# One inference step of a hybrid decoder: seven-product output projections, sliding-window rows in 4 KB pieces, and another order of the decode jobs

## The chip, the cores and the metric

The kernel runs on one core of one Trainium2 chip. The metric is the device time of the program in microseconds (us), the median of three runs. Everything is float32.

## The reference

One layer computes, for 512 prompt tokens and 8 decode sequences with one new token each (520 columns in all):

```python
xn = rmsnorm(x); qa, kvc, kvs, kvw, gn, ga, qd, kvd, krp, gb, ma, mb = split(xn @ w_in)
o_a  = g0 * compressed + g1 * selected(top 16 blocks of 64) + g2 * sliding(512)   # NSA, 8 heads, 2 KV heads
o_lat = softmax(q_lat @ c.T + q_pe @ kr.T) @ c                                    # MLA on latents, 8 heads
o_b  = o_lat @ w_kv_up[..., MLA_NOPE:]
pa = (o_a * silu(ga)) @ w_proj_a            # 512 -> 1024
pb = (o_b * silu(gb)) @ w_proj_b            # 512 -> 1024
h  = sigmoid(ma) * pa + sigmoid(mb) * pb    # ma, mb: 1024 -> 1024 of xn
y  = x + rmsnorm(h @ w_out)
```

A decode sequence has 4096 cached tokens: 32 pages of 128, found through a page table. Per page the latent branch reads the latents (stored twice, plain and transposed: 256 KB) and the rotary keys; the sliding branch reads 512 cached rows per sequence, the selected branch 16 blocks of 64 rows per sequence and KV head. The kernel also returns the new cache rows.

## The kernel before, in words

**First part (to about 204 us of the profile).** The input projection of all tokens, the pooling of the compressed cache, and the preparation of queries, keys and values.

**Middle part (204 to 528 us).** A loop over steps `d` (0 to 49). Each step does a fixed share of the prompt's attention: scores of two units (`scores`, L1064), transposes of the exponentials (`transposes`, L1072) and outputs of the step two earlier (`outputs`, L1085). Steps 0 to 15 are the latent branch, 16 to 47 the selected and sliding ones; in steps 16 to 47 the width of a unit goes through 128, 256, 384 and 512 columns, two steps each. Between these the decode work is laid out by tables written by hand:

- A *latent job* is 8 pages, 2 MB (2.1 million bytes). A *latent pair* is two jobs that share a softmax; there are 16 pairs, jobs 0 to 31. `latent_pair(p2, d, d2)` puts the scores of the two jobs (L1165, the second also L1169 for the rotary keys) into steps `d` and `d2` and their outputs (L1180) into step `d2 + 1`. The softmax between is transposed in L1209.
- A *cached job* is also 2 MB: two for the sliding window (W0, W1: four sequences each) and four for the selected blocks (S0 to S3). `cached(g, d)` puts the key transposes (`dec_keys`, L1132) into the end of step `d`, the scores (L1142) into `d + 1` (and `d + 2` for the selected ones), the outputs (L1151) one step later.
- 16 *gate halves* (`gate_half`, L1196) are put into steps by `G_at`; the products use the input `X2`, which VectorE scales from step `X2_FIRST` on, `X2_PER` pieces per step.

All 38 jobs of the middle part go through four slots of 2 MB (three of `ring`, and `XG`), in the order of the list `LOADS`. A slot is free for the next job once the outputs of the job in it are done (`slot_free`). The latent and window jobs, the gate weights (1 MB each) and `X2` (2 MB) are issued by SP, strictly in the order of its program (L601 to L642); the gathers of selected blocks and rotary keys by GpSimd.

Before, the pairs stand in steps (0,1), (3,4), (6,7), (9,10), (12,13); then six groups of four steps, each a pair and a cached job (pairs at 15, 19, ..., 35, keys at 16, 20, ..., 36); then five pairs at 39 to 48.

**Last part (528 us to the end).** For each quarter `q` of the 1024 channels: tiles mb, ma (gates, 1024 deep) and pb, pa (projections, 512 deep), two tiles of 128 channels each; then the output projection `wo` (L1391), five token tiles. A pair of gate tiles is computed by `gate_pair` with seven block products where a plain product has eight: the stationary 128x128 blocks, four deep, and the moving half rows of 260 columns are combined by VectorE into sums s1 to s4 and t1 to t4, and the products p1, p6, p5, p7, p2, p3, p4 (L1346) are added by VectorE (L2344) in banks 0 to 3. The first mb pair is plain (L1378). The pa and pb tiles are plain products (L1383), and VectorE gates each half row from PSUM (L2393) and adds (L2396). Joins of the decode results (`JOIN_AFTER`) are laid between the products of the first quarter.

## Time and profile before

| what | us |
|---|---|
| median of 3 runs (lowest, highest) | 755.15 (754.85, 757.24) |
| the profiled execution's own time | 758.71 |
| span of the profiled execution | 756.9 |
| TensorE busy | 702.4 (93%) |
| VectorE, ScalarE, GpSimd busy | 405.6, 209.9, 123.8 |
| mean granted TensorE clock | 0.973 of full |
| DMA moved | 170.27 MB, mean 225 GB/s |

The span runs from the first to the last instruction of the profiled execution. Busy time is that of the engine's own instructions; the wait for a semaphore is idle time, and the profile names what ended it. Granted clock is the clock that TensorE was allowed, 1.0 being 2.4 GHz.

### The profile page before, as it was taken

The page shows a single profiled execution, that of the slowest core. Times are in us where ns is not written, and L with a number is a line of the kernel's source. Part 1 is how long each engine was busy: PE and PEld are TensorE (multiplying, and loading weights), DVE is VectorE, ACT ScalarE, POOL GpSimd, SP SyncE. Part 2 cuts the span into 40 slices and gives each one's busy share as a digit, 9 for nine tenths or more (in the row PEclk, how much of TensorE's full clock was granted, in tenths as well). Part 3 has the DMA queues.
Part 4 walks back from the last instruction along what each step waited for, and adds up shares of the span by engine and source line. Part 5 has one row for each costly group of instructions (what it writes and reads, how often), then busy time and mean ns, then how long its engine had stood idle before and what let it go on. Part 6 is the DMA issues. An engine that isn't in the chain of part 4 may idle for free.

```text
span 756.9 us, 14328 instructions
## 1 busy us (share of the span) xinstructions
PE 702.4 (93%) x5335; PEld 456.8 (60%) x5335; DVE 405.6 (54%) x1158; ACT 209.9 (28%) x570; POOL 123.8 (16%) x130
## 2 busy tenths in 40 slices
PE   6999999999989976889998999879999999999996
PEld 2444444546555654566675666547878888886452
DVE  2196998579366656654464554542644343422144
ACT  0502216553244434333334442321100101010111
POOL 0343440221041321221303202320000000000000
PEclk9999999999899999889999999989999999999998
DMA  9999995933489999966665785996210303017011
GB/s 341 411 392 418 420 419 204 365 160 94 165 279 331 333 373 317 350 227 223 233 239 178 283 280 179 347 319 251 105 56 0 112 1 111 1 56 307 29 47 39
DMA packets 60438, 170.27 MB, mean 225 GB/s; under 512 B 7537, under 2 KB 11786, under 8 KB 53586
## 3 DMA queue, kind: packets, MB, share of 16 engines
q1 hardware_dynamic: 50424, 120.68, 44.7%
q0 software_dynamic: 9600, 48.38, 16.1%
q8 instruction: 43, 0.70, 0.4%
q10 hardware_dynamic: 346, 0.29, 0.1%
q14 instruction: 25, 0.20, 0.1%
HBM read 164.99 MB, written 8.52 MB: 229 GB/s over the span
## 4 chain that ended last, share of the span: by engine, by line
PE 75%; DMA 10%; SPq 5%; issue 5%; DVE 3%; ACT 2%; another core or an unknown queue 1%; DVEq 0%; ACTq 0%
PE bank L1346 11%; PE bank L1383 7%; PE bank L1391 7%; PE bank L799 7%; PE bank L1196 6%; PE bank L1180 4%; PE bank L1085 4%; DMA W<-w_attn 3%; PE bank L1064 3%; PE bank L958 3%; PE bank L1165 3%; PE bank L1072 2%; DMA projP<-x 2%; PE bank L1132 2%; DMA ring<-latent 2%
## 5 line engine op out<-in xcount | busy, mean ns | idle before, releaser
L799 PE MATMUL bank<-W,XG 128*128 128x494 f32 x256 | 112.4, 587 | 7.8 <-DMA W<-w_attn 7.8
L663 POOL DMA_INDIRECT KRR<-krT,idxi x64 | 61.5, 962 | 225.2 <-PE bank L1169 210.4
L799 PEld LDWEIGHTS bank<-W,XG 128*128 128x128 f32 x256 | 47.6, 193 | 58.7 <-issue 49.1
L1412 ACT ACTIVATE projP<-bank 128x128 f32<-128x128 f32 (+5 forms) x79 | 30.9, 392 | 116.4 <-PE bank L1346 49.6
L1412 ACT ACTIVATE W<-bank 128x512 f32<-128x512 f32 (+2 forms) x68 | 39.6, 582 | 76.2 <-PE bank L1132 17.9
L1196 PE MATMUL bank<-W 128*128 128x260 f32 x256 | 60.4, 389 | 0.0
L1594 ACT ACTIVATE projP<-bank,projP 128x128 f32<-128x128 f32 (+3 forms) x96 | 49.8, 525 | 29.4 <-DVE projP L2063 28.6
L2344 DVE TENSOR_TENSOR projP<-projP,bank 128x260 f32<-128x260 f32 x49 | 20.2, 424 | 65.3 <-PE bank L1346 65.3
L2063 DVE CUSTOM_DVE_ANT_0 bank<-bank,maskb 128x128 f32<-128x128 f32 (+3 forms) x96 | 45.7, 508 | 15.2 <-PE bank L1064 7.3
L1196 PEld LDWEIGHTS bank<-W 128*128 128x128 f32 x256 | 47.3, 190 | 10.4 <-issue 3.2
L663 POOL DMA_INDIRECT ring<-cmp,idxi x32 | 38.7, 1210 | 71.2 <-DVE VV L1774 50.1
L1391 PE MATMUL bank<-ring,W 128*128 128x512 f32 x112 | 49.5, 593 | 0.0
L1064 PE MATMUL bank<-W 64*128 64x128 f32 (+7 forms) x192 | 46.5, 470 | 1.7 <-issue 1.1
L1774 DVE TENSOR_TENSOR VV<-ring 128x1024 f32<-128x1024 f32 x32 | 39.1, 1222 | 7.3 <-DMA ring<-cmp,idxi 5.4
L1072 PE MATMUL bank<-cst,projP 128*128 128x128 f32 x240 | 37.2, 282 | 3.1 <-issue 1.4
L1346 PE MATMUL bank<-ring 128*128 128x260 f32 x168 | 38.2, 383 | 0.0
L1391 PEld LDWEIGHTS bank<-ring,W 128*128 128x128 f32 x112 | 21.2, 190 | 26.1 <-issue 25.8
L1165 PE MATMUL bank<-ring,projP 128*32 128x128 f32 x800 | 28.5, 278 | 9.0 <-DMA ring<-latent 7.2
L1072 PEld LDWEIGHTS bank<-cst,projP 128*128 128x128 f32 x240 | 27.5, 142 | 12.5 <-issue 6.7
L1346 PEld LDWEIGHTS bank<-ring 128*128 128x128 f32 x168 | 31.8, 190 | 5.3 <-issue 0.4
L1180 PE MATMUL bank<-ring,projP 128*32 128x256 f32 x400 | 29.2, 418 | 3.7 <-issue 2.9
L1165 PEld LDWEIGHTS bank<-ring,projP 128*32 128x32 f32 x800 | 20.9, 110 | 18.6 <-issue 18.0
(389 smaller groups left out, 1099.0 us busy)
## 6 DMA issues: line engine op xcount, KB each, us to landing
ring<-latent SPq DMA_DIRECT2D x200, 256.0 KB
XG<-latent SPq DMA_DIRECT2D x56, 256.0 KB
W<-w_gate SPq DMA_DIRECT2D x12, 1024.0 KB, 4.7
W<-w_attn SPq DMA_DIRECT2D x16, 494.0 KB, 10.8
ring<-w_out SPq DMA_DIRECT2D x2, 2048.0 KB
o_win<-win SPq DMA_DIRECT2D x1, 4088.0 KB
W<-xT SPq DMA_DIRECT2D x1, 2080.0 KB, 13.2
projP<-x SPq DMA_DIRECT2D x1, 2048.0 KB
```

Of the source, the lines that this page charges most:

```text
L663: pool.indirect_dma_start(out=dst, out_offset=None, in_=src, in_offset=bass.IndirectOffsetOnAxis(ap=idxi[:, col:col + 1], axis=0)).then_in ...
L799: mm = pe.matmul(bank[2 * (u % 2) + n][:, 0:GW], XG[:, k * TOK + tl * P:k * TOK + (tl + 1) * P], w_part(half, k, n), start=(k == 0), stop= ...
L1064: pe.matmul(bank[x % 2][:, 0:width], q, kk, start=True, stop=True).then_inc(S["s"], 1)
L1072: mm = pe.transpose(pt_bank(u)[:, kb * P:(kb + 1) * P], Pb[u % 4][:, kb * P:(kb + 1) * P], ident)
L1165: pe.matmul(bank[5][32 * j:32 * j + 32, 0:P], latent_q(b, ck, 2 * i2 + q2), page(m, j, q2, 256 + ck * P, 256 + (ck + 1) * P), start=(i2 == ...
L1180: mm = pe.matmul(bank[7][32 * j:32 * j + 32, 0:256], latent_p(j, 2 * i2 + q2), page(m, j, q2, 0, 256), start=(i2 == 0 and q2 == 0), stop=( ...
L1196: mm = pe.matmul(bank[6][:, 0:HALF], gate_w[g % 2][:, at:at + P], X2[:, k * TOK + hf * HALF:k * TOK + (hf + 1) * HALF], start=(k == 0), st ...
L1346: mm = pe.matmul(bank[n][:, 0:HALF], stationary(a, kk), moving(b, kk), start=(kk == 0), stop=(kk == 3))
L1383: mm = pe.matmul(bk[:, 0:HALF], job(job_of[kind](x))[:, at + k * 512 + (x % 4) * P:at + k * 512 + (x % 4 + 1) * P], o[:, k * TOK + hf * HA ...
L1391: mm = pe.matmul(bk[:, :], h_[k][:, x * P:(x + 1) * P], w, start=(k == 0), stop=(k == KM - 1))
L1412: return act.activation(dst, src, ACT.Copy, scale=scale)
L1594: act.activation(Pb[u % 4][:, 0:w], bank[u % 2][:, 0:w], ACT.Exp, bias=NMp[:, u:u + 1], scale=-1.0, accum_out=RSp[:, u:u + 1]).then_inc(S[ ...
```

## The change

**The decode order.** Four latent pairs stand in front, four steps apart; then six groups of a pair and a cached job, the first three 3 steps apart and the others 4; then six latent pairs, two steps apart. SP's order and the step of each gather follow.

```diff
-        LOADS = [J_MLA + m for m in range(12)] + [J_WIN, J_MLA + 12, J_MLA + 13, J_WIN + 1, J_MLA + 14, J_MLA + 15]
+        LOADS = [J_MLA + m for m in range(10)] + [J_WIN, J_MLA + 10, J_MLA + 11, J_WIN + 1, J_MLA + 12, J_MLA + 13]
         for r in range(4):
-            LOADS += [J_SLC + r, J_MLA + 16 + 2 * r, J_MLA + 17 + 2 * r]
-        LOADS += [J_MLA + m for m in range(24, 32)]
+            LOADS += [J_SLC + r, J_MLA + 14 + 2 * r, J_MLA + 15 + 2 * r]
+        LOADS += [J_MLA + m for m in range(22, 32)]
-        for p2, (d, d2) in enumerate(((0, 1), (3, 4), (6, 7), (9, 10), (12, 13))):
-            latent_pair(p2, d, d2)
-        for g in range(6):
-            latent_pair(5 + g, 15 + 4 * g, 16 + 4 * g)
-            cached(g, 16 + 4 * g)
-        for p2, d in ((11, 39), (12, 41), (13, 43), (14, 45), (15, 47)):
+        for p2, d in enumerate((0, 4, 8, 12)):
             latent_pair(p2, d, d + 1)
-        G_at = {d: i for i, d in enumerate((23, 25, 26, 27, 29, 30, 31, 33, 34, 35, 37, 38, 41, 43, 48, 49))}
+        for g, d in enumerate((15, 18, 21, 25, 29, 33)):
+            latent_pair(4 + g, d, d + 1)
+            cached(g, d + 1)
+        for p2, d in enumerate((37, 39, 41, 43, 45, 47)):
+            latent_pair(10 + p2, d, d + 1)
+        G_at = {d: i for i, d in enumerate((23, 24, 25, 27, 28, 29, 31, 32, 33, 35, 36, 38, 41, 43, 48, 49))}
-        X2_FIRST, X2_PER = 18, 3
+        X2_FIRST, X2_PER = 21, 6
...
-            for m in range(3, 12):
+            for m in range(3, 10):
                 latents(m)
             windows(0)
-            latents(12)
+            latents(10)
+            latents(11)
+            windows(1)
             sp.wait_ge(S["s"], 32)
             sp.dma_start(X2, t["xT"]).then_inc(S["x2_in"], 16)
-            latents(13)
-            windows(1)
             sp.wait_ge(S["o_ps"], 16)
             gate(0)
             gate(1)
-            for m in range(14, 19):
+            for m in range(12, 17):
                 latents(m)
             gate(2)
-            for m in range(19, 22):
+            for m in range(17, 20):
                 latents(m)
             gate(3)
-            for m in range(22, 25):
+            for m in range(20, 24):
                 latents(m)
             gate(4)
-            for m in range(25, 30):
+            for m in range(24, 30):
                 latents(m)
```

**The window rows.** A partition now takes four neighbouring rows of a sequence (4 KB in one run) where it took four rows 128 apart (1 KB each). The order of keys within a softmax changes, not its result.

```diff
-                    sp.dma_start(dst, t["win"][4 * r + j].rearrange("(r p) c -> p r c", p=P)).then_inc(S[slot_sem(n)], 16)
+                    sp.dma_start(dst, t["win"][4 * r + j].rearrange("(p r) c -> p r c", p=P)).then_inc(S[slot_sem(n)], 16)
```

**The projections.** The pb and pa tiles are computed in pairs by the seven products too, blocks two deep, in banks 4 to 7. The order within a quarter is pb, pb, pa, pa.

```diff
-            tail += [(kind, c) for c in (2 * q, 2 * q + 1) for kind in ("pb", "pa")]
+            tail += [(kind, c) for kind in ("pb", "pa") for c in (2 * q, 2 * q + 1)]
-            def gate_pair(v, g):
+            def pair(v, kind):
+                gates = v in GATE_PAIRS
+                inner = 4 if gates else 2
+                src = X2 if gates else OA if kind == "pa" else OB
...
                 for i, name in enumerate(PRODUCTS):
                     if i < 4:
+                        bank_free(pe, v, PRODUCT_BANK[name])
                     if name == "p6":
+                        if gates:
+                            pe.wait_ge(S["gate_sums"], GATE_PAIRS.index(v) + 1)
+                        else:
+                            pe.wait_ge(S["proj_sums"], 2 * tail[v][1] // 2 + (2 if kind == "pa" else 1))
+                            pe.wait_ge(S["o_sums"], 2 if kind == "pa" else 1)
...
-                    for kk in range(4):
+                    for kk in range(inner):
```

VectorE forms the sums of the weights (four operations of 128x256 per projection pair, `proj_sums`), the sums of the moving rows (four operations of 128x520 for OB and four for OA, once, `output_sums`), adds the seven products of each projection pair, and gates 520 columns at a time:

```diff
+            def gate_outputs(v):
+                for r in range(2):
+                    dve.wait_ge(S["z_by_act"], act_at[tile_no["ma" if kind == "pa" else "mb", x + r]])
+                    dve.wait_ge(S["z_by_dve"], dve_at[v, "c21" if r else "c12"])
+                    out = pa_t[r] if kind == "pa" else h_[x + r]
+                    mark(dve.scalar_tensor_tensor(out, gate, 1.0, out, ALU.add, ALU.mult))
+                if kind == "pa":
+                    settle()
+                    for r in range(2):
+                        dve.tensor_tensor(h_[x + r], h_[x + r], pa_t[r], ALU.add).then_inc(S["h"], 1)
...
+            for q in range(4):
+                if q:
+                    add_p6(mb); gate_sums(2 * q); add_p5_p7(mb); add_p2_p3(mb); add_p4(mb)
+                add_p6(ma)
+                join("lat") if q == 0
+                proj_sums("pb", q)
+                add_p5_p7(ma)
+                join("turn") if q == 0
+                proj_sums("pa", q)
+                gate_sums(2 * q + 1) if 0 < q < 3
+                add_p2_p3(ma)
+                join("obd"), output_sums("pb") if q == 0
+                add_p4(ma)
+                add_p6(pb)
+                output_sums("pa") if q == 0
+                add_p5_p7(pb); add_p2_p3(pb); add_p4(pb); gate_outputs(pb)
+                add_p6(pa); add_p5_p7(pa); add_p2_p3(pa)
+                gate_sums(1) if q == 0
+                add_p4(pa); gate_outputs(pa)
```

(The last block is drawn together: one line stands for a call, or a call under the condition beside it.) ScalarE copies the first product of each projection pair and waits for VectorE's last read of the buffer, and `wo` waits for `h` once per channel tile.

## Rows read from the trace of the kernel before

**Rows 1.** Busy time by stage: us, busy of each engine, TensorE clock, DMA share, GB/s.

```profile
203.70:273.30 69.60, 62.69 (x921) 41.39 (x921) 46.59 (x176) 27.74 (x95) 18.94 (x20) 1.00 0.94 321
273.30:320.90 47.60, 35.44 (x423) 23.93 (x423) 28.41 (x100) 18.14 (x56) 11.49 (x12) 0.89 0.97 343
320.90:432.60 111.70, 104.29 (x1140) 74.23 (x1139) 60.30 (x217) 42.03 (x128) 25.00 (x27) 0.97 0.66 235
432.60:528.40 95.80, 84.80 (x1000) 57.66 (x1000) 42.90 (x151) 27.95 (x90) 16.85 (x18) 0.95 0.77 272
561.60:691.20 129.60, 129.60 (x593) 112.36 (x592) 52.07 (x113) 12.81 (x31) 0.00 (x0) 1.00 0.22 81
```

**Rows 2.** The chain that ended last: start, us, what; one quarter of the last part.

```profile
561.64 14.03 PE bank L1383 x64
575.67 24.55 PE bank L1346 x112
```

**Rows 3.** TensorE in order of time, steps 13 to 20: start, us, instruction, count, idle before.

```profile
260.52 1.08 PE L1165 MATMUL bank<-ring,projP 128*32 128x128 f32 x32
266.76 1.93 PE L1180 MATMUL bank<-ring,projP 128*32 128x256 f32 x32 [1.60 <-issue]
279.31 2.82 PE L1132 MATMUL bank<-cst,ring 128*128 128x128 f32 x12 [3.44 <-issue]
297.91 1.08 PE L1165 MATMUL bank<-ring,projP 128*32 128x128 f32 x32 [0.82 <-DMA ring<-latent]
304.33 2.82 PE L1132 MATMUL bank<-cst,XG 128*128 128x128 f32 x12 [4.53 <-DMA XG<-win]
```

**Rows 4.** Short stretches, columns as in rows 1.

```profile
243.50:273.50 30.00, 27.54 (x371) 17.80 (x371) 20.71 (x78) 12.69 (x43) 7.56 (x8) 1.00 0.99 333
300.00:310.00 10.00, 5.67 (x25) 4.72 (x25) 3.37 (x9) 2.79 (x8) 3.29 (x4) 0.66 1.04 384
680.00:684.00 4.00, 4.00 (x20) 3.45 (x20) 1.28 (x3) 0.00 (x0) 0.00 (x0) 1.00 1.00 426
```

**Rows 5.** TensorE in order of time, keys of S0, steps 24 and 25.

```profile
331.19 1.54 PE L1132 MATMUL bank<-cst,ring 128*128 128x128 f32 x12
334.14 0.66 PE L1072 MATMUL bank<-cst,projP 128*128 128x128 f32 x4 [0.97 <-issue]
334.64 0.60 PE L1132 MATMUL bank<-cst,ring 128*128 128x128 f32 x4
337.21 0.45 PE L1209 MATMUL bank<-cst,W 128*128 128x128 f32 x1 [1.54 <-ACT W L1412]
```

**Rows 6.** TensorE in order of time, steps 39 to 47: latent scores; starts of steps 39, 41.

```profile
450.52 1.13 PE L1064 MATMUL bank<-W 64*128 64x512 f32 x4
459.30 0.49 PE L1064 MATMUL bank<-W 64*128 64x128 f32 x4
463.27 0.69 PE L1165 MATMUL bank<-ring,projP 128*32 128x128 f32 x5 [1.00 <-issue]
477.42 1.08 PE L1165 MATMUL bank<-ring,projP 128*32 128x128 f32 x32 [1.69 <-DMA ring<-latent]
506.75 1.39 PE L1165 MATMUL bank<-ring,projP 128*32 128x128 f32 x32 [2.77 <-DMA ring<-latent]
```

**Rows 7.** SP's queue in order of time: first of the latent jobs issued after step 41's outputs.

```profile
467.91 17.83 SPq L578 DMA_DIRECT2D ring<-latent  x24
```

**Rows 8.** Groups of VectorE's instructions, 560 to 757 us: count, busy us, mean ns.

```profile
L2344 DVE TENSOR_TENSOR projP<-projP,bank 128x260 f32<-128x260 f32 x43 | 17.7, 424 | 56.7 <-PE bank L1346 56.7
L2332 DVE TENSOR_TENSOR ring<-W,ring 128x512 f32<-128x512 f32 x6 | 4.2, 692 | 0.2
```

**Rows 9.** VectorE in order of time, 540 to 580 us: the end of the last join.

```profile
559.74 0.19 DVE L2292 TENSOR_TENSOR OB<-OB,bank 128x32 f32<-128x32 f32 x1 [0.54 <-PE bank L1306]
```

**Rows 10.** All engines in order of time: the load of w_out and the first wo product.

```profile
677.40 0.80 SPq L581 DMA_DIRECT2D ring<-w_out  x2
691.23 3.17 PE L1391 MATMUL bank<-ring,W 128*128 128x512 f32 x7
```

More of the change, by code:

```diff
@@ L421, in build @@
         last_tile = {J_P0: tile_no["pa", 3], J_P1: tile_no["pa", 7]}
-        PAIRED = [v for v, (kind, x) in enumerate(ztiles) if kind in ("ma", "mb") and x % 2 == 0 and v]
+        PAIRED = [v for v, (kind, x) in enumerate(ztiles) if kind != "wo" and x % 2 == 0 and v]
+        GATE_PAIRS = [v for v in PAIRED if ztiles[v][0] in ("ma", "mb")]
+        OWNER, in_banks = {}, {}
+        for v in range(0, len(ztiles), 2):
+            base = 4 if ztiles[v][0] in ("pa", "pb") else 0
+            OWNER[v], in_banks[base] = in_banks.get(base), v
         PRODUCTS = ("p1", "p6", "p5", "p7", "p2", "p3", "p4")
@@ L2331, in gate_sums @@
                 settle()
-                dve.tensor_tensor(s_("s4"), a12, s_("s2"), ALU.subtract).then_inc(S["gate_sums"], 1)
-            def pair_sums(v, kind, x):
-                dst = tanh_a if kind == "ma" else tanh_b
-                c11, c12, c21, c22 = dst[0][:, 0:HALF], dst[0][:, HALF:TOK], dst[1][:, 0:HALF], dst[1][:, HALF:TOK]
-                def joined(i):
-                    if (v, i) in JOIN_AFTER:
-                        join(JOIN_AFTER[v, i])
-                def add(out, a, product):
-                    return dve.tensor_tensor(out, a, bank[PRODUCT_BANK[product]][:, 0:HALF], ALU.add).then_inc(S["z_by_dve"], 1)
+                return dve.tensor_tensor(s_("s4"), a12, s_("s2"), ALU.subtract)
@@ L2346, in pair_sums, with add, add_p6 @@
+            def add(v, out, a, product):
+                dve.wait_ge(S["z_ps"], product_at[v, product])
+                dve.tensor_tensor(out, a, pair_bank(v, product)[:, 0:HALF], ALU.add).then_inc(S["z_by_dve"], 1)
+            def add_p6(v):
                 dve.wait_ge(S["z_by_act"], act_at[v, "p1"])
```

271 lines of the change are left out of this document (159 added, 112 removed).

## The prediction

> **What bounds the kernel now.** I read the stages first: the borders in [rows 1] are the starts of steps 0, 16, 23 and 37 of the middle part and, at 528.4, of the last part. TensorE is the engine to follow everywhere. In the last part it never rests: 129.6 of 129.6 us in the four quarters. In the middle part it rests 6.9 us in steps 0 to 15, 12.2 in 16 to 22, 7.4 in 23 to 36 and 11.0 in 37 to 49. The DMA column says which of these are transfers: share 0.94 and 0.97 up to step 23, then 0.66, then 0.77. Then the chain [rows 2], which in the last part is nothing but TensorE: a quarter is 14.03 us of plain projections and 24.55 us of seven-product gates. Then TensorE in order of time [rows 3, 5, 6] for the single waits: for the window rows (3.44 and 4.53 us), for the copies of transposed keys (0.97 and 1.54), and at the end for latents (1.0, 1.69, 2.77). So a change must either take TensorE work away in the last part or rearrange the transfers so that fewer steps wait.
>
> **Projections: work removed.** A gate pair is 7 products of 4 blocks; two of them are 56 matmuls in 24.55 us, 0.438 us each [rows 2]. The plain projections of a quarter are 2 kinds x 2 tiles x 2 halves x 4 blocks = 32 matmuls in 14.03 us, again 0.438. After the change they are 2 pairs x 7 products x 2 blocks = 28. Per quarter 4 x 0.438 = 1.75 us, over four quarters **-7.0 us**, all on the path, since TensorE is busy without a break there.
>
> **Projections: what VectorE gets.** An add of 260 columns is 0.42 us, an operation of 512 columns 0.69 [rows 8]. A 520-column operation isn't in the trace: between 0.69 and two of 260, 0.85; I take 0.70. The 256-column sums lie between 0.42 (260 columns) and half of 0.69; I take 0.42. Per quarter: 28 adds (11.9), gate sums 8 x 0.69 (5.5), projection sums 8 x 0.42 (3.4), gating and adding 6 x 0.70 (4.2): 25 us in a quarter of 36.8. It fits, but it works in order. From the second quarter on the tightest place is the second product group: p3 of a projection pair starts 5 x 0.877 = 4.4 us after the pair does, and needs VectorE's add of p6. Ahead of that add stands at most the gating of the pair before, 1.4 us, which ends 2.3 us into the pair: no wait. gate_sums (2.8 us) stands between adds of a gate pair, whose products last 1.75 us each; p4 waits for the add of p5, which ends some 7.5 us into the pair, and p4 starts at 10.5: hidden. In the first quarter it isn't hidden. The last join ends at 559.93 [rows 9]; only then can OB's sums be formed, 4 x 0.70 + 0.2, ready at 562.9. The pb pair starts at 561.64 [rows 2], its p6 wants them at 562.5: 0.6 us late. Then OA's sums (3.0 us) stand ahead of the adds of p5 and p7: p4 waits 0.6, and pa's first product, whose bank p2 must leave, 0.4. **+1.6 us**; from 0 (the sums hidden by a late join anyway) to 5 (a wait of that size in every quarter's first pair).
>
> **The load of w_out** starts with the end of the last ma pair and had 691.23 - 677.40 = 13.8 us [rows 10]; now 12.3. It is 4.19 MB: at 426 GB/s [rows 4] 9.8 us, and with about 2 us around it 11.9. Cost 0, or 1 if that slack is misread.
>
> **Window rows in 4 KB.** W1 landed 6.4 us after the latent job issued ahead of it (304.33 - 297.91, rows 3): 2.1 MB at 328 GB/s in 1 KB rows. Latents in 2 KB rows go at 333, large rows at 426 [rows 4]. Nothing shows 4 KB in the middle part: between 328 and 426; I take 420, so 5.0 us, 1.4 us less twice. It counts only inside the transfer-bound stretch below. The Trainium skill ("DMA: Bandwidth & Descriptors", Specifications) gives 512 B as the least transfer for line rate; by that the 4 KB rows would bring nothing and the sum below would be 2.8 us longer. The trace leans against it: 328 and 426 both lie above 512 B.
>
> **The order, front.** Steps 0 to 13 lose one pair: two scores of 1.08 with the rotary part, its transposes and outputs of 1.93 [rows 3], about 4.5 us that comes back at the end. The steps themselves shrink no further, since they rest only 6.9 us. But a slot is refilled only when a pair's outputs are done, and pairs now stand four steps apart: 4 x (69.6 - 4.5)/16 = 16.3 us [rows 1] against 4.46 MB (two jobs and keys) at 333 GB/s = 13.4. Three times 2.9 us, about 2 us before step 3, and 2 us from step 14 to 17: 13 us in which nothing is loaded. What must have landed before the keys of S0 (end of step 22): jobs 3 to 13, W0, W1, S0 (14 x 2.1), X2 and two gate loads (4.2), rotary keys 1.8: 35.4 MB. At 333 GB/s 106.3 us; less 2 x 1.4 for the windows and 2.7 for X2 and gates at 426; plus the 13 us; plus 1.5 for the last landing: 203.7 + 114.5 = 318.2 to 319. Keys of S0 and the rest of step 22: 3.5 us and, after such a wait, half clock: 1.5 more (the keys of W1 took 2.82 us after their wait, those of S0 1.54, rows 3, 5). Step 23 starts at **324**, against 320.9: **+3.1**. By then both kernels have done the same work within 0.1 us (one cached job's keys, 2.0 us, against one pair's outputs, 1.9). So the window waits (3.44, 4.53) go, and waits for jobs 11 to 13 and S0 in steps 19 to 22 take their place. Bounds: 319 (all at 380) to 328 (gaps add up).
>
> **The order, middle.** From step 23 on three key stages are left where there were four. One costs 0.97 + 1.54 = 2.5 us of waiting [rows 5]: **-2.5**, from -0.5 (the new places have other widths) to -2.5. Leads of three steps at 8 us cover two jobs of 13 us; no new wait.
>
> **The order, end.** Six pairs, two steps apart, from 37. A pair's slots are free after the step that follows it: for jobs 24 and 25 now at the end of 39, before after 37 and 39. From release to landing takes 477.42 - 467.91 = 9.5 us [rows 6, 7]. Steps 39 and 40 need 459.30 - 450.52 = 8.8 us of work [rows 6]; job 24 lands 3.5 + 9.5 = 13.0 after step 39 starts and is wanted at 9.4: 3.6 to 4 us of waiting, less the 1.7 us that the same scores lost in any case (1.00 and smaller gaps, rows 6): **+2.2**, from 0 to 8 (every later pair a bit later as well). The gate halves in 41 and 43 cover the next two.
>
> **Sum.** -7.0 + 1.6 + 3.1 - 2.5 + 2.2 = **-2.6 us** on a profiled execution of 758.71 (span 756.9), which lies 3.6 above the median. On the median of 755.15: **752.5 us**. This kernel's runs can't tell less than 0.3%, 2.3 us, from no change.
>
> **Rivals.**
>
> *The order pays (0.24).* For it: only 0.66 of DMA is used from 23 to 36, and 384 GB/s was reached amid gates and windows [rows 4]; at that rate S0 lands 5 us earlier, and fewer, later pairs in front leave the early steps less crowded. Against it: the gaps. Middle part 3 us shorter: 755.15 - 5.4 - 3 = 746.8.
>
> *The debt of loads at the end and before step 23 (slower, 0.26).* One mechanism: slots are released in pairs and too late, so TensorE waits at half clock. Place: steps 19 to 22 and 39 to 48. Price: step 23 at 328 (+7), waits of 2 more us at each of the three last pairs (+6 with the first), no gain at the keys: middle part +11, 755.15 - 5.4 + 11 = 760.8. It decides from +7.7 in the middle part on. For it: latents were waited for at 1.69 and 2.77 us with five pairs already, share 0.77 with waits. The clock belongs to it: granted 0.66 in the stretch that holds the wait of 4.53 us [rows 3, 4]. The Trainium skill ("TensorE: Matmul & The Clock Gate", HAM oscillation — how this bites in real kernels) says that transfer waits bring the engine back at half clock again and again; the row agrees.
>
> *VectorE bounds the projections (0.10).* Each pair of products waits for its adds, 0.9 us in eight pairs: 7 us, the gain is gone: 755.15 + 2.8 = 758.
>
> **How the numbers follow.** The forecast has 0.40 with its own range of 748.5 to 756.5 (unknown costs of 1 to 5 us each way). Faster by over 0.3% (under 752.9): 0.22 of it and 0.23 of the first rival: 0.45. Within: 0.17 of it, 0.01, 0.04 and 0.04 of the others: 0.26. Slower: 0.29. The range 744.5 to 761.5 leaves out a tenth on each side.
>
> **What would show it.** Projection products of two blocks at 0.44 us a matmul, 12.3 us a quarter; a gap of about 0.6 us before p6 of the first pb pair and none in later quarters. No wait before the keys of W0; waits for `latent` in steps 19, 21, 22, and step 23 starting at 324. A wait of some 4 us in step 41. The last part starting at about 531. I am wrong on the front if step 23 starts before 320 or after 328, and on the whole if the middle part moves by more than 6 us either way.

## The result, and the profile after

The changed kernel takes 759.56 us (median of 42 runs, 756.14 to 766.96). The kernel before, run beside it on the same chip, takes 756.09 (42 runs, 748.33 to 763.77). The ratio of the two is 1.0057 with a 95% interval of 1.0040 to 1.0075: the change costs 4.3 us. I had forecast 752.5, a small gain. The profiled execution has a span of 760.3 us against 756.9, at a mean granted clock of 0.965 against 0.973.

The stages first, with the columns of [rows 1] and the same borders in terms of steps (0, 16, 23 and 37 of the middle part, then the last part to its end). Profile of the changed kernel, busy time by stage:

```profile
202.50:265.50 63.00, 59.44 (x818) 38.58 (x818) 45.87 (x173) 26.72 (x92) 15.12 (x16) 1.00 0.82 285
265.50:328.50 63.00, 38.53 (x511) 26.16 (x510) 27.66 (x98) 19.73 (x60) 15.41 (x16) 0.86 0.88 327
328.50:441.10 112.60, 107.53 (x1155) 75.49 (x1154) 63.02 (x228) 44.20 (x134) 22.76 (x24) 0.98 0.66 228
441.10:534.60 93.50, 80.56 (x1003) 55.92 (x1003) 41.52 (x144) 25.11 (x84) 19.19 (x20) 0.91 0.83 286
534.60:760.30 225.70, 216.00 (x1042) 159.78 (x1040) 123.88 (x291) 28.31 (x75) 0.00 (x0) 0.99 0.20 73
```

| stage | before [rows 1] | after | difference | forecast |
|---|---|---|---|---|
| step 0 to step 23 | 117.2 | 126.0 | +8.8 | +3.1 |
| step 23 to the last part | 207.5 | 206.1 | -1.4 | -0.3 |
| last part | 228.5 | 225.7 | -2.8 | -5.4 |
| together | 553.2 | 557.8 | +4.6 | -2.6 |

(228.5 is the span of 756.9 less 528.4.) The loss lies ahead of step 23. Steps 16 to 22 took 47.6 us and now take 63.0, and TensorE's work in them grew by only 3 us: it rests 24.5 us there, where it rested 12.2. From step 0 to step 23 together its busy time is the same in both kernels (98.1 and 98.0 us), so the 8.8 us are rest alone: 19.1 us before, 28.0 after. The DMA share fell from 0.94 to 0.82 in the steps before, and from 0.97 to 0.88 in these.

TensorE in order of time shows the waits one by one (start, us, instruction, count, idle before and what ended it). The changed kernel from step 16 on:

```profile
269.70 1.53 PE L1176 MATMUL bank<-cst,ring 128*128 128x128 f32 x12 [1.70 <-DMA ring<-win]
288.02 1.94 PE L1209 MATMUL bank<-ring,projP 128*32 128x128 f32 x32 [4.82 <-DMA ring<-latent]
293.02 1.53 PE L1176 MATMUL bank<-cst,ring 128*128 128x128 f32 x12 [2.01 <-DMA ring<-win]
314.59 1.94 PE L1209 MATMUL bank<-ring,projP 128*32 128x128 f32 x32 [11.78 <-DMA ring<-latent]
324.10 1.53 PE L1176 MATMUL bank<-cst,ring 128*128 128x128 f32 x12
328.52 1.13 PE L1108 MATMUL bank<-W 64*128 64x512 f32 x4
467.63 1.93 PE L1209 MATMUL bank<-ring,projP 128*32 128x128 f32 x32 [4.22 <-DMA ring<-latent]
```

In [rows 3] the waits of this region were 3.44 and 4.53 us, for windows. Now they are 1.70 and 2.01 for windows, and 4.82 and 11.78 for latent jobs 11 and 12. The keys of S0 (324.10) follow without a wait: they had been figured as the last landing, and were not. After the wait of 11.78 us it is 13.9 us until step 23 starts at 328.52. In these TensorE works at half clock for the first 4.1 us, and rests another 2.7 for results of VectorE. The same stretches, columns as in [rows 1]:

```profile
272.00:282.00 10.00, 9.05 (x146) 5.56 (x143) 5.81 (x25) 4.81 (x16) 0.19 (x1) 1.00 0.48 158
282.00:292.00 10.00, 4.20 (x58) 2.74 (x50) 2.91 (x14) 1.94 (x8) 1.02 (x2) 0.83 1.03 385
292.00:302.00 10.00, 8.44 (x81) 4.83 (x81) 5.87 (x18) 4.82 (x13) 3.17 (x4) 1.00 0.99 405
302.00:312.00 10.00, 0.81 (x6) 0.42 (x4) 2.47 (x9) 1.72 (x5) 3.35 (x4) 0.65 1.04 396
312.00:322.00 10.00, 7.41 (x122) 5.51 (x122) 2.62 (x9) 0.49 (x1) 0.00 (x0) 0.66 0.75 268
314.59:318.73 4.14, 4.14 (x64) 3.34 (x68) 0.00 (x0) 0.00 (x0) 0.00 (x0) 0.50 0.91 334
```

First the transfers have nothing to do (share 0.48, 158 GB/s from 272 to 282), then TensorE has nothing to do (0.81 of 10 us from 302 to 312) while 396 GB/s move. SP's queue tells why (start, us, DMAs issued):

```profile
278.12 4.37 SPq L622 DMA_DIRECT2D ring<-latent  x8
282.54 1.90 SPq L609 DMA_DIRECT2D ring<-win  x4
284.49 1.54 SPq L655 DMA_DIRECT2D W<-xT  x1
286.07 0.93 SPq L634 DMA_DIRECT2D W<-w_gate  x2
287.78 11.74 SPq L622 DMA_DIRECT2D ring<-latent  x8
```

Job 11 goes out only at 278.12, when the outputs of step 17 have freed its slot. Behind it in order stand W1, X2 (2.1 MB), two gate weights (2.1 MB) and only then job 12, which is wanted sooner than X2 and the gates. The packets of job 12 run from 301.8 us on, and they are not alone: S0's gather, issued by GpSimd from 301.59 on, moves its 2.1 MB at the same time. The DMA queues from 302.0 to 314.5 (queue, packets, MB, share of the 16 engines):

```profile
q1 hardware_dynamic: 1527, 2.85, 60.7%
q0 software_dynamic: 576, 2.10, 42.7%
```

So job 12 took 12.6 us from its first packet to its landing, where job 11 had taken 8.8. By the semaphore events of the trace, job 12 and S0 have both landed at 314.5, and job 13 lands last, at 320.7, just ahead of its scores at 320.95. So two landings are late here: without any wait for job 12, the scores of job 13 could have started only 0.2 us sooner.

### The profile page after: what moved, and what is told of

It reads as the page before. It is cut to its first block, busy times and chain, and to the rows that moved or that the text cites. A ratio compares the mean times of both kernels' runs of the same rounds, so it can differ in the third digit from the quotient of the medians.

```text
span 760.3 us, 14386 instructions
## 1 busy us (share of the span) xinstructions
PE 695.5 (91%) x5303; PEld 449.0 (59%) x5303; DVE 439.4 (58%) x1230; ACT 212.1 (28%) x578; POOL 123.3 (16%) x130
## 4 chain that ended last, share of the span: by engine, by line
PE 78%; DMA 7%; SPq 5%; DVE 4%; issue 4%; another core or an unknown queue 1%; ACT 0%; DVEq 0%; ACTq 0%
PE bank L1396 17%; PE bank L843 13%; PE bank L1436 7%; PE bank L1240 6%; DMA ring<-latent 5%; PE bank L1129 4%; SPq L622 4%; PE bank L1209 3%; PE bank L1108 3%; PE bank L1002 3%; PE bank L1224 3%; PE bank L1428 2%; PE bank L1116 2%; PE bank L1176 1%; PE bank L1062 1%
## 5 line engine op out<-in xcount | busy, mean ns | idle before, releaser
L843 PEld LDWEIGHTS bank<-W,XG 128*128 128x128 f32 x256 | 47.6, 193 | 57.5 <-issue 47.8
L1457 ACT ACTIVATE projP<-bank 128x128 f32<-128x128 f32 (+5 forms) x87 | 33.9, 392 | 123.3 <-PE bank L1116 58.0
L1240 PE MATMUL bank<-W 128*128 128x260 f32 x256 | 60.4, 389 | 0.0
L2404 DVE TENSOR_TENSOR projP<-projP,bank 128x260 f32<-128x260 f32 x83 | 33.8, 422 | 45.5 <-PE bank L1396 44.8
L1209 PEld LDWEIGHTS bank<-ring,projP 128*32 128x32 f32 x768 | 22.7, 120 | 33.4 <-issue 32.6
L1396 PE MATMUL bank<-W 128*128 128x260 f32 x144 | 34.7, 384 | 0.4 <-DVE projP L2400 0.4
L1116 PEld LDWEIGHTS bank<-cst,projP 128*128 128x128 f32 x240 | 26.9, 140 | 12.7 <-issue 6.9
```

Of the source, the lines that this page charges most:

```text
L843: mm = pe.matmul(bank[2 * (u % 2) + n][:, 0:GW], XG[:, k * TOK + tl * P:k * TOK + (tl + 1) * P], w_part(half, k, n), start=(k == 0), stop= ...
L1116: mm = pe.transpose(pt_bank(u)[:, kb * P:(kb + 1) * P], Pb[u % 4][:, kb * P:(kb + 1) * P], ident)
L1209: pe.matmul(bank[5][32 * j:32 * j + 32, 0:P], latent_q(b, ck, 2 * i2 + q2), page(m, j, q2, 256 + ck * P, 256 + (ck + 1) * P), start=(i2 == ...
L1240: mm = pe.matmul(bank[6][:, 0:HALF], gate_w[g % 2][:, at:at + P], X2[:, k * TOK + hf * HALF:k * TOK + (hf + 1) * HALF], start=(k == 0), st ...
L1396: mm = pe.matmul(pair_bank(v, name)[:, 0:HALF], stationary(a, kk), moving(b, kk), start=(kk == 0), stop=(kk == inner - 1))
L1457: return act.activation(dst, src, ACT.Copy, scale=scale)
```

## The experiments

Each ratio is against the kernel before, run on the same chip. "Middle part" is from step 0 to the start of the last part, in the profiled execution: 324.7 us before, 332.1 after. Single executions scatter there: in the kernel before with one gate half moved from step 48 to 46 (below), the unchanged stretch from step 0 to step 37 took 234.8 us against 228.9. So the ratios decide and the profiles show the place; a difference of 2 or 3 us between two profiles shows nothing by itself.

**The two halves of the change.** The first kernel is the changed one with the old decode order (4 KB rows and products stay). The second is the kernel before with the new order alone, and the third the kernel before with the 4 KB rows alone.

```diff
 old order put back (and SP's order and the gathers' steps with it)
-        for p2, d in enumerate((0, 4, 8, 12)):
+        for p2, (d, d2) in enumerate(((0, 1), (3, 4), (6, 7), (9, 10), (12, 13))):
...
 4 KB rows alone, on the kernel before
-                    sp.dma_start(dst, t["win"][4 * r + j].rearrange("(r p) c -> p r c", p=P)).then_inc(S[slot_sem(n)], 16)
+                    sp.dma_start(dst, t["win"][4 * r + j].rearrange("(p r) c -> p r c", p=P)).then_inc(S[slot_sem(n)], 16)
```

> The changed kernel with the decode order of before: products and 4 KB window rows stay. Theory (the loss is the order's alone): the middle part, first step to first tile of the last part, is back at 325 us or a little less (changed kernel 332.3), the last part stays at 225.5; total ratio to before about 0.994 (0.991 to 0.997). Rival (the products cost something elsewhere, or the slower state of the middle part is not the order's): middle part stays above 329, ratio at or above 1.0.

> The kernel before with the new decode order alone: plain projections, 1 KB window rows. Theory: the waits in steps 19 and 21 and the late step 41 are there as in the changed kernel, plus up to 3 us for the 1 KB rows; the last part is 228.5; ratio to before 1.009 to 1.015. Rival (order and products interact): ratio near 1.00.

> The kernel before with the window rows in 4 KB pieces and nothing else. Theory (a few tenths in the transfer-bound stretch): the waits before the keys of W0 and W1 (3.44 and 4.53 us in the one before) sum to 5 to 6.5 us, the last part stays at 228.5, ratio 0.996 to 1.000. Rival (rows of 1 KB already run at the line rate): both waits and the total as before, ratio 0.999 to 1.001.

| kernel | ratio | 95% interval | step 0 to 23 | middle part | last part |
|---|---|---|---|---|---|
| 4 KB and products, old order | 0.9961 | 0.9926 to 0.9996 | 115.4 | 325.2 | 226.1 |
| new order alone | 1.0087 | 1.0050 to 1.0123 | 125.1 | 330.4 | 228.6 |
| 4 KB alone | 0.9956 | 0.9924 to 0.9989 | 116.1 | 324.0 | 228.5 |
| whole change | 1.0057 | 1.0040 to 1.0075 | 126.0 | 332.1 | 225.7 |

The deviations of the first two rows add up to that of the last: -0.0039 + 0.0087 = +0.0048, against +0.0057. So the new order is the loss, 0.0087 x 756 = 6.6 us, and the rest of the change is a gain of 3 us. The place is as plain: step 23 comes 114.4 to 119.9 us after step 0 in the six kernels with the old order, and 121.2 to 126.8 in the eight with the new one. The new order alone has the same waits as the whole change. TensorE of that kernel:

```profile
285.53 1.94 PE L1165 MATMUL bank<-ring,projP 128*32 128x128 f32 x32 [4.10 <-DMA ring<-latent]
292.28 2.79 PE L1132 MATMUL bank<-cst,ring 128*128 128x128 f32 x12 [3.77 <-DMA ring<-win]
312.36 1.93 PE L1165 MATMUL bank<-ring,projP 128*32 128x128 f32 x32 [9.44 <-DMA ring<-latent]
```

The 4 KB rows alone shorten the first window wait to 1.83 us (3.44 in rows 3) and the second to 4.17 (4.53), and step 23 comes 1.1 us earlier after step 0. What the products add is seen in the last part: it takes 228.5 or 228.6 us in all four kernels with plain projections, and 225.7 to 226.1 in all seven that have the products in the order of the change. The ratios of the first and third kernel cannot tell it. A kernel with the products alone was not run.

**Which load stands in the way of job 12.** Two orders of SP's queue on the changed kernel: X2 ahead of job 11, and job 12 ahead of X2 and the gates.

```diff
 X2 first
+            sp.wait_ge(S["s"], 32)
+            sp.dma_start(X2, t["xT"]).then_inc(S["x2_in"], 16)
             latents(11)
             windows(1)
-            sp.wait_ge(S["s"], 32)
-            sp.dma_start(X2, t["xT"]).then_inc(S["x2_in"], 16)
...
 job 12 first
             latents(11)
             windows(1)
+            latents(12)
             sp.wait_ge(S["s"], 32)
...
-            for m in range(12, 17):
+            for m in range(13, 17):
```

> The changed kernel, SP issues the load of X2 ahead of latent job 11 and window W1 (between job 10 and job 11). Theory (step 21 waits because job 12 is last in a queue of transfers that was idle before, from 272 to 282 us at a DMA share of 0.48): the wait of 11.8 us in step 21 falls by about 5 (2.1 MB at 400 GB/s), step 23 starts 4 to 5 us earlier, total ratio to the changed kernel 0.994, to before about 1.000. Rival (the volume is the limit, not its place): the waits of steps 19 and 21 together (16.6 us) stay within 2 us, since job 11 and W1 come later by what job 12 gains.

> The changed kernel, SP issues job 12 ahead of X2 and the two gate loads. Theory (total volume before the keys of S0 decides): the wait in step 21 falls to 1 to 4 us, but 4.2 MB follow it, so steps 22 and 23 wait 6 to 9 us instead, and step 23 starts within 3 us of the changed kernel's. Rival (only job 12's place in the queue costs): step 23's gate half starts 8 us earlier and the total is at or below that of before.

X2 first: 0.9998 (0.9960 to 1.0036), step 23 comes 124.0 us after step 0. Job 12 first: 1.0041 (1.0011 to 1.0071), 125.6 us. TensorE with X2 first:

```profile
287.73 1.93 PE L1209 MATMUL bank<-ring,projP 128*32 128x128 f32 x32 [4.67 <-DMA ring<-latent]
305.63 1.08 PE L1209 MATMUL bank<-ring,projP 128*32 128x128 f32 x32 [1.00 <-DMA ring<-latent]
318.51 1.94 PE L1209 MATMUL bank<-XG,projP 128*32 128x128 f32 x32 [6.43 <-DMA XG<-latent]
```

and with job 12 first:

```profile
321.11 1.93 PE L1210 MATMUL bank<-XG,projP 128*32 128x128 f32 x32 [6.24 <-DMA XG<-latent]
```

X2 first uses the time in which nothing else can be loaded, so the wait for job 12 falls from 11.78 to 1.00 us; but job 13, one step later, is then waited for by 6.43. Of the 10.8 us only 2.0 come back at step 23. I had expected 4 to 5. (The ratio is 0.006 below that of the whole change, as expected, though the profile shows less.) Job 12 first makes its wait vanish and gives back 0.4 us at step 23. The steps 16 to 22 of that kernel:

```profile
264.80:327.50 62.70, 44.50 (x513) 31.02 (x512) 27.73 (x99) 19.95 (x60) 14.22 (x15) 0.78 0.87 328
```

With job 12 first, job 13 is waited for by 6.24 us, and TensorE rests 18.2 us in these steps, 6.3 less than in the changed kernel; but it is busy 44.5 us with the same work instead of 38.5, at a clock of 0.78 instead of 0.86. (Part of that lies at the keys of W0 and W1, 2.82 us instead of 1.53 each, which the edit doesn't touch.) Whether it rests or works slowly ahead of job 13 makes no difference to step 23, which follows from where job 13 lands. And that hardly moved: its scores start 116.6 us after step 0 with X2 first, 119.2 with job 12 first and 118.5 in the changed kernel. So what is late is not one load but the sum of the bytes ahead of step 22.

**Who takes the bandwidth from job 13.** S0's gather is issued by GpSimd at 301.59 in the changed kernel, beside SP's jobs 12 and 13. Here, on X2 first, it waits until job 13 has landed.

```diff
                     slot_free(pool, n)
+                    if p2 == 6:
+                        job_landed(pool, J_MLA + 13)
```

> As e3_x2_first, and GpSimd issues the gather of S0 only when latent job 13 has landed. Theory (job 13 comes late in step 22 because S0's gather on the other queue takes turns with it): the 6.4 us wait for job 13 falls to 1 to 3 us, and the keys of S0 at the end of step 22 wait 5 to 9 us instead; step 23 starts up to 3 us later than in e3. Rival (job 13 is late by SP's own order, X2 and gates in front): its wait stays above 5 us and S0's comes on top.

```profile
310.97 1.08 PE L1211 MATMUL bank<-XG,projP 128*32 128x128 f32 x32 [2.89 <-DMA XG<-latent]
323.23 2.82 PE L1178 MATMUL bank<-cst,ring 128*128 128x128 f32 x12 [10.16 <-DMA ring<-slc,idxi]
```

This is one execution. The wait for job 13 falls from 6.43 to 2.89 us, and its scores start 110.3 us after step 0, 6.3 us sooner than with X2 first (116.6). The keys of S0 are then waited for by 10.16 us, a little more than the 5 to 9 expected, and step 23 comes after 126.8 us (124.0 with X2 first). The two queues share the engines: beside a gather of 2.1 MB, job 13 lands 6.3 us later. The Trainium skill ("DMA: Bandwidth & Descriptors", the part on arbitration under Queues, rings and completion order) says that each DMA engine takes turns between the queues it has work for, a packet at a time; the run agrees that they share, and does not show in what portions.

**Gate weights behind the latents.** On X2 first, the two gate loads go behind jobs 12 and 13.

```diff
             latents(11)
             windows(1)
+            latents(12)
+            latents(13)
             sp.wait_ge(S["o_ps"], 16)
             gate(0)
             gate(1)
-            for m in range(12, 17):
+            for m in range(14, 17):
```

> The new order as in e3_x2_first, and SP issues the two gate loads behind latent jobs 12 and 13. Theory (bytes in the queue between step 17 and step 22 set when step 23 starts; each 2.1 MB ahead of job 13 costs 5 us): job 13 lands 4 to 5 us earlier, the 6.4 us wait in step 22 falls to 1 to 3 us, step 23 starts 122.4 to 120 us after step 0 (e3: 124.0, changed kernel 126.0). Rival (job 13 is bound by its slot, released in step 20, and by S0's gather beside it): its wait stays above 5 us and step 23 at 123.5 to 124.5.

Measured 1.0008 (0.9974 to 1.0043); step 23 after 121.2 us (124.0 with X2 first). The wait for job 13 is 4.01 us, between the two theories. TensorE of this kernel:

```profile
286.06 1.94 PE L1211 MATMUL bank<-ring,projP 128*32 128x128 f32 x32 [4.52 <-DMA ring<-latent]
314.52 1.93 PE L1211 MATMUL bank<-XG,projP 128*32 128x128 f32 x32 [4.01 <-DMA XG<-latent]
```

The profile gives back 2.8 us at step 23, but the ratio is no better than that of X2 first. With the latents ahead of the gates the front is still 4 us longer than the 117.2 of the kernel before: the wait of 4.52 us for job 11 stands, and none of the orders tried reaches it, because its slot comes free only at the outputs of step 17. The kernels side by side:

| kernel | scores of job 13, us after step 0 | step 23, us after step 0 |
|---|---|---|
| whole change | 118.5 | 126.0 |
| X2 first | 116.6 | 124.0 |
| job 12 first | 119.2 | 125.6 |
| X2 first, S0 behind job 13 | 110.3 | 126.8 (S0 waited for) |
| X2 first, gates behind job 13 | 114.1 | 121.2 |

**The end of the middle part.** Pairs stand two steps apart from 37 on, and a wait of 4.22 us had come up in step 41. On X2 first, the gate half of step 38 goes to step 40, and the load of the fifth gate weight behind jobs 24 and 25.

```diff
-        G_at = {d: i for i, d in enumerate((23, 24, 25, 27, 28, 29, 31, 32, 33, 35, 36, 38, 41, 43, 48, 49))}
+        G_at = {d: i for i, d in enumerate((23, 24, 25, 27, 28, 29, 31, 32, 33, 35, 36, 40, 41, 43, 48, 49))}
...
-            for m in range(20, 24):
+            for m in range(20, 26):
                 latents(m)
             gate(4)
-            for m in range(24, 30):
+            for m in range(26, 30):
```

> As e3_x2_first, and the gate half of step 38 stands in step 40, with SP's gate load behind latent jobs 24 and 25. Theory (the wait in step 41 is the time from the release of the slots in step 39 to the landing, and any TensorE work between covers it): the wait of 3.9 us in step 41 falls to under 1 us, the last part starts 3 us earlier than in e3, ratio to before 0.996. Rival (the end is bound by the volume of transfers): the wait in step 41 goes, but those in 42 to 47 grow by the same 3 us.

Measured 0.9979 (0.9946 to 1.0011), middle part 324.9 (329.8 with X2 first). The wait in step 41 (3.90 us with X2 first) is gone, and those behind it grew by 0.8 us only (7.3 in all, 6.5 with X2 first), so the volume of the transfers is not the limit there. The size of the gain is less sure: the ratios 0.9998 and 0.9979 differ by less than their intervals, and the two profiled executions lie 1.5 us above and 1.6 below their medians. What is left from step 41 on:

```profile
473.49 1.10 PE L1209 MATMUL bank<-ring,projP 128*32 128x128 f32 x32 [2.07 <-DMA ring<-latent]
502.32 1.94 PE L1209 MATMUL bank<-ring,projP 128*32 128x128 f32 x32 [2.42 <-DMA ring<-latent]
509.74 1.08 PE L1209 MATMUL bank<-ring,projP 128*32 128x128 f32 x32 [1.34 <-DMA ring<-latent]
```

The same idea on the kernel before, alone: its gate half of step 48 goes to step 46, ahead of the latent scores that had waited 2.77 us [rows 6].

```diff
-        G_at = {d: i for i, d in enumerate((23, 25, 26, 27, 29, 30, 31, 33, 34, 35, 37, 38, 41, 43, 48, 49))}
+        G_at = {d: i for i, d in enumerate((23, 25, 26, 27, 29, 30, 31, 33, 34, 35, 37, 38, 41, 43, 46, 49))}
```

> The kernel before with the gate half of step 48 in step 46 and nothing else. Theory (it covers the wait of 2.8 us in step 47, and step 48 no longer holds back the outputs of the last pair): last part starts 3 to 5 us earlier (324.7 us after step 0 in the one before), ratio 0.993 to 0.996. Rival (the gain of e10's middle part was the scatter of one execution): middle part within 1.5 us of before, ratio 0.998 to 1.001.

Measured 0.9946 (0.9912 to 0.9980). No latent job is waited for in step 47 any more. Step 37 to the last part, columns as in [rows 1], against 95.80 us at clock 0.95 there:

```profile
435.30:526.20 90.90, 81.59 (x1001) 55.94 (x1000) 43.20 (x151) 27.92 (x90) 16.79 (x18) 0.98 0.82 287
```

TensorE's busy time is 3.2 us shorter for the same work: the wait had also cost the clock. Moving one half gate tile by two steps brings 0.0054 x 759.7 = 4.1 us (the interval reaches from 1.5 to 6.7), more than the last part gained by the whole change (2.8). This execution took 234.8 us from step 0 to step 37, against 228.9, with nothing changed there; so its middle part is 325.6 all the same, where the expectation had it 3 to 5 us shorter and its rival less than 1.5 us away. The ratio and the last 13 steps speak for the expectation, the middle part of this one execution doesn't.

**The last part.** The changed kernel has three short waits there that the kernel before has not:

```profile
569.14 1.99 PE L1396 MATMUL bank<-W 128*128 128x260 f32 x8 [0.36 <-DVE projP L2400]
584.31 5.50 PE L1396 MATMUL bank<-ring 128*128 128x260 f32 x24 [1.06 <-DVE ring L2370]
694.56 2.81 PE L1436 MATMUL bank<-ring,W 128*128 128x512 f32 x6 [1.31 <-issue]
```

The first repair, on the kernel with the old order: `wo` waits for each half of w_out by itself, and OA is gated and summed ahead of the last join.

```diff
-                if (kind, x) == ("wo", 0):
-                    job_landed(pe, J_WO1)
+                            if x == 0 and hf == 1 and k == 0:
+                                job_landed(pe, J_WO1)
...
                     join("turn")
+                    output_sums("pa")
...
                 add_p6(pb)
-                if q == 0:
-                    output_sums("pa")
```

> The old decode order with products and 4 KB rows (as e1_old_order), and two repairs of the last part: the first wo product waits for its half of w_out only, and the decode columns of OA are gated and OA's sums formed after the join 'turn', ahead of the last join. Theory (the products' gain was cut by VectorE's queue in the first quarter and by the second half of w_out): the 1.7 us wait before wo and the 1.1 us wait of the second mb pair go, the 0.4 us before p6 of the first pb pair stays; last part 226.1 to 223.0, ratio to before 0.992 (e1: 0.9961). Rival (wo waits for h and not for w_out): the wait of 1.4 us before wo stays and the last part is 224.5.

Measured 0.9899 (0.9857 to 0.9940), from six executions; the last part takes 224.6 us (226.1 with the old order alone), where 223.0 had been expected. These 1.5 us are 0.002 of the 0.006 by which the ratio fell; the rest is within the two intervals. The waits of that kernel in the last part:

```profile
561.05 1.99 PE L1396 MATMUL bank<-W 128*128 128x260 f32 x8 [1.54 <-DVE projP L2400]
575.50 5.50 PE L1396 MATMUL bank<-ring 128*128 128x260 f32 x24 [1.06 <-DVE ring L2370]
```

The wait for w_out is gone, so it had been the second half's landing, not the instruction stream. But OA's sums only moved the queue on VectorE: OB's now come later, and p6 waits 1.54 us instead of 0.36. So the second repair orders VectorE by when each result is wanted, and takes the gate half to step 46 too:

```diff
                 add_p6(pb)
+                if q == 0:
+                    proj_sums("pa", q)
                 add_p5_p7(pb)
...
                 add_p6(pa)
+                if q == 0:
+                    gate_sums(1)
                 add_p5_p7(pa)
                 add_p2_p3(pa)
-                if q == 0:
-                    gate_sums(1)
```

(`proj_sums("pa", q)` runs at its old place only for q > 0.)

> As e7_tail_repaired, with the weight sums of the first pa pair behind the last join, the weight sums of the second mb pair right behind pa's first add, and the gate half of step 48 in step 46. Theory (order of VectorE's work in the first quarter costs 1.5 + 1.1 us; the wait in step 47 is release to landing and can be covered): before p6 of the first pb pair 0.4 us instead of 1.5, no wait before the second mb pair, last part 224.6 to 222.4; the wait of 3.5 us in step 47 under 1; total ratio to e7 0.993 to 0.996, to before 0.984 to 0.988. Rival (the end of the middle part is bound by volume): the wait of step 47 moves to step 48, middle part as in e7.

Measured **0.9855 (0.9821 to 0.9889)**, 745.18 us against 757.10 beside it: this kernel beats both. One wait is left in its last part, which takes 222.6 us:

```profile
551.16 1.99 PE L1396 MATMUL bank<-W 128*128 128x260 f32 x8 [0.36 <-DVE projP L2400]
```

Its stages, columns and borders as in [rows 1]:

```profile
202.20:271.60 69.40, 62.19 (x921) 41.38 (x921) 46.75 (x176) 27.69 (x95) 18.85 (x20) 1.00 0.94 327
271.60:316.60 45.00, 33.84 (x423) 22.28 (x422) 28.26 (x100) 18.11 (x56) 11.46 (x12) 0.92 0.96 355
316.60:426.10 109.50, 102.86 (x1140) 73.49 (x1139) 60.46 (x217) 41.76 (x128) 25.01 (x27) 0.98 0.67 241
426.10:516.60 90.50, 81.86 (x999) 55.74 (x999) 42.83 (x151) 27.93 (x90) 16.67 (x18) 0.98 0.82 288
```

Against [rows 1] steps 16 to 22 are 2.6 us shorter (4 KB rows), steps 37 to 49 5.3 (the gate half). The last part is 5.9 shorter than 228.5 (products and repairs). The 2.2 us of steps 23 to 36 have no edit behind them that I can name, and may be scatter. The profiled execution took 740.94 us, 4.2 less than the median.

**Can the new order be repaired as well?** The last kernel takes everything together with the new order: X2 first, gates behind job 13, gate halves at 40 and 46, and the last part of the best kernel.

```diff
-        G_at = {d: i for i, d in enumerate((23, 24, 25, 27, 28, 29, 31, 32, 33, 35, 36, 38, 41, 43, 48, 49))}
+        G_at = {d: i for i, d in enumerate((23, 24, 25, 27, 28, 29, 31, 32, 33, 35, 36, 40, 41, 43, 46, 49))}
```

> The new decode order with every repair: X2 first, gate loads behind jobs 12 and 13, gate halves in steps 40 and 46, and the last part of e10. Theory (the order lost through what stood in SP's queue and uncovered waits, all of which can be moved; only job 13's and job 11's waits are its own): middle part 317 to 320 us (changed kernel 332.1), last part 222.5, ratio to before 0.984 to 0.990, no better than e10. Rival (the order itself keeps a debt of at least 5 us): middle part above 322, ratio above 0.990.

Measured 0.9870 (0.9820 to 0.9919). The intervals of this kernel and of the best one overlap, so the total doesn't rank them. In the profile the middle part takes 323.2 us, where 317 to 320 had been expected and more than 322 stood for an order that keeps a debt; the last part is 222.5, as with the old order. Steps 16 to 22 of this kernel:

```profile
260.90:320.60 59.70, 44.26 (x513) 30.86 (x512) 27.62 (x99) 19.95 (x60) 15.11 (x16) 0.80 0.89 331
```

The clock is 0.80 there and the DMA share 0.89, against 0.92 and 0.96 in the best kernel. By its profile this kernel keeps the debt of its rival (above 322), by its ratio, from six executions, it doesn't (0.990 and more was the rival's). So it stays open whether the order keeps a debt.

## Why the prediction was wrong

**The products: right.** The forecast had 0.438 us a matmul for both kinds of pairs. The chain of waits of the changed kernel (start, us, what) is one piece from the second quarter to `wo`:

```profile
584.31 108.94 PE bank L1396 x496
```

The chain counts weight loads with the matmuls, as the x112 of [rows 2] did for 56, so these are 248 matmuls in 108.94 us, 0.439 us each. TensorE never waits in them, and the rival in which VectorE bounds the projections is refuted.

**The first quarter: right in place, and one wait overlooked.** The pb and pa pairs took 13.6 us (567.74 to 581.33) where 12.28 are work: +1.3 against +1.6. (The forecast's own figures, sums ready at 562.9 and wanted at 562.5, make its first wait 0.4 us and not 0.6, and 0.36 was measured.) But gate_sums(1), which stands behind the adds of p5, p7, p2 and p3 of the pa pair, came 1.06 us late as well. The prediction placed gate_sums only inside gate pairs, where it is hidden. VectorE in order of time shows it in a row after the add of p6 (0.42 us at 581.08): four sums of 0.69, and TensorE starts 0.15 us after the fourth.

```profile
581.08 0.42 DVE L2404 TENSOR_TENSOR projP<-projP,bank 128x260 f32<-128x260 f32 x1 [0.87 <-PE bank L1396]
583.47 0.69 DVE L2370 TENSOR_TENSOR ring<-W,ring 128x512 f32<-128x512 f32 x1
```

**w_out: wrong by 1.3 us.** I gave it 11.9 us from issue to landing and it took some 13.5 (issued at 681.0, first `wo` product at 694.56). The load in three stretches, columns as in [rows 1]:

```profile
681.00:683.00 2.00, 2.00 (x10) 1.72 (x10) 0.56 (x2) 0.73 (x2) 0.00 (x0) 1.00 0.57 131
683.00:692.00 9.00, 9.00 (x43) 7.80 (x42) 6.01 (x14) 0.39 (x1) 0.00 (x0) 1.00 1.01 431
692.00:694.60 2.60, 1.29 (x7) 0.82 (x5) 1.67 (x4) 0.00 (x0) 0.00 (x0) 1.00 0.90 369
```

The rate was right (431 GB/s in the middle), and 4.13 of the 4.19 MB had moved by 692. The 2 us put around the bytes were too few: the first 2 us carry 0.26 MB, and the last packets and their landing last until 694.5, together 3.7. The load of x, issued 0.85 us behind w_out, moves from 692.2 on and is not what held it up. In the kernel before the same load landed at 690.1, 12.7 us after its issue, so that its slack was 1.2 us of the 13.8 in [rows 10] and the 12.3 us left by the change were too short in any case. With the 1.06 us above this makes 2.4 us of loss that the forecast had not, and the first quarter's adds took 0.3 back: 2.1 of the 2.6 us by which the last part missed its forecast.

**The 4 KB rows: right.** I counted on 2.8 us at the windows. Alone the rows give 0.44% (interval 0.11 to 0.76), 3.3 us. The two window waits show 2.0 of it (7.97 us in [rows 3], 6.00 now). Another 1.3 is the clock: behind the shorter wait the keys of W0 take 1.53 us, where [rows 3] has 2.82. All four kernels with the old order and 4 KB rows have both (a first wait of 1.58 to 1.83 us, keys in 1.53). The Trainium skill ("DMA: Bandwidth & Descriptors", Specifications), with its 512 B as the least transfer for line rate, would, as the prediction read it, have them bring nothing. The run speaks against that: with rows of 1 KB the kernel was slower than with rows of 4 KB.

**The order, front: the step that failed.** The sum took one landing, that of S0's keys as the last of 35.4 MB, at 318.2 to 319, and put 5 us of work behind it. The bytes came about as figured: the slots were freed too late (share 0.48 from 272 to 282), then the transfers ran at 385 to 405 GB/s, and the last of the loads landed at 320.7, 118.2 us after step 0 against the 115.3 to which the forecast's terms add up. (It wrote 114.5; its 324 needs 115.3. And its lower bound, all at 380 GB/s, works out at 316 for step 23 and not at 319.) That S0 comes last and is the landing that counts is false. S0 landed at 314.5, had 4.4 us behind its keys, and was not waited for. The landings that count are two latent jobs. Job 12 ended its wait at 314.59 with 13.9 us behind it, and job 13 landed at 320.7 with 7.6 us behind its scores: both lead to 328.5. The prediction named waits for jobs 11 to 13 in its text, but its sum has no price for them; those for jobs 11 and 12 were 4.82 and 11.78 us, and job 13, which it also named, had none. So the term was +8.8 and not +3.1, and measured from step 0 it lies 1.7 us beyond even the upper bound (328 - 203.7 = 124.3, against 126.0). The forecast of this term also had no wait before the keys of W0; there was one of 1.70 us.

By the prediction's own signs it is wrong on the front (step 23 after 328: it started at 328.5) and on the whole (the middle part moved by 7.4 us, more than 6). That the time lies within its wide range of 744.5 to 761.5 says little, since the range held every rival.

This is the mechanism of the rival called the debt of loads: slots released too late, and TensorE waiting at half clock in steps 19 to 22. The new order alone has these waits, and with the old order they are gone. X2 first and job 12 first move the wait on to job 13, and the gather held back moves it on to S0; two gate loads put behind job 13 bring step 23 forward by 2.8 us. What is short is the whole of the bytes. The rival gave 760.8 us, from +11 in the middle part (its own two terms, +7 and +6, make 13); measured were +7.4 and 759.56. By its own reckoning +7.7 would have been needed for a loss that can be measured; +7.4 was enough since the last part gave back only 2.8. In steps 39 to 48 it is confirmed in part only: a wait of 4.22 us in step 41, as the forecast had it (3.6 to 4), and no further loss at the later pairs (2.95 us in step 47, against 2.77).

**The order, middle: right in total.** Three key stages instead of four were to give -2.5 and the end +2.2. Together 207.5 became 206.1, -1.4. The two parts cannot be told apart, since steps of the two orders hold different work.

**The clock.** Granted clock was 1.00 from 292 to 302 (2.4 GHz), 0.65 in the window that holds most of the wait of 11.78 us and 0.66 in the one behind it. There it is 0.50 (1.2 GHz) in the first 4.1 us of work, which costs about 2.1 us, an estimate from 4.14 us busy at half clock; the forecast had 1.5 for such a wait. What such a wait costs beyond itself is seen at the key matmuls of W1: 2.82 us in [rows 3], behind 4.53 us of waiting, and 1.53 in the changed kernel, behind 2.01.

## What to carry to other kernels

When buffers come free later than before, add to each landing the work that still stands behind it: the landing with the largest sum decides, and two can be equal, so that mending one brings nothing. Count what another queue moves at the same time with the bytes that stand ahead. A large load that nobody needs soon belongs where no buffer is free anyway, and not ahead of a load that is waited for. Work of TensorE that fits anywhere is best put in front of a wait: half a gate tile at step 46 brought half a per cent, in the wait and in the slow clock behind it.

## What the runs showed of the hardware

- Window loads in rows of 4 KB instead of 1 KB make the whole kernel faster, at a ratio of 0.9956 (0.9924 to 0.9989), with the same bytes moved.
- A hardware queue and GpSimd's gathers take the engines from each other: without the gather beside it, job 13 came 6.3 us sooner, and the gather's own user waited 10.16 us (one execution). From 302.0 to 314.5 us of the changed kernel they moved 2.85 and 2.10 MB.
- At a DMA share near 1 the rate is not one figure: 333 GB/s where latents are nearly all of it [rows 4], 385 to 405 from 282 to 312 of the changed kernel, with W1, X2, gates and a gather among the loads, and 431 for w_out. What of this is row length no run here separates.
- The same work takes TensorE longer at a lower granted clock: with job 12 first it is busy 44.5 us in steps 16 to 22 (clock 0.78) against 38.5 (0.86), though it rests 6.3 us less.
- One kernel's executions lie 15 us apart (748.33 to 763.77 in 42 runs of the kernel before), and 11 or 12 runs against 17 to 34 gave ratios to within 0.3 to 0.4% each way.
